# An even number of expert items, four of them behind the loop, and freed result buffers told to ScalarE by GpSimd

**Profile.** How to read it: one execution, slowest core, us unless ns; L and a number is a source line. 1 busy time by engine, 2 the same in 40 slices (tenths; PEclk the granted TensorE clock), 3 DMA queues, 4 the chain that set the end, 5 groups by cost and what they waited for, 6 DMA issues and landing times.

```text
span 1580.5 us, 29151 instructions
## 1 busy us (share of the span) xinstructions
PE 1490.0 (94%) x9554; PEld 1273.0 (81%) x9554; DVE 922.1 (58%) x1595; ACT 584.0 (37%) x1052; POOL 842.7 (53%) x697
## 2 busy tenths in 40 slices
PE   6999999999979999979999999999999999999980
PEld 5799989899834675758999888999998889999970
DVE  3332788787867866444555555555556555555642
ACT  6433545444444231102333333333333333333333
POOL 0332153360601313345667777777777777778751
PEclk9999999999989999999999999999999999999995
DMA  5389521112070011436999999999999999999956
GB/s 188 95 264 303 185 80 43 63 60 73 28 294 31 17 54 54 161 118 226 334 330 337 325 329 330 328 336 341 340 328 329 329 330 340 329 334 331 329 153 229
DMA packets 104441, 356.77 MB, mean 226 GB/s; under 512 B 28191, under 2 KB 38404, under 8 KB 83406
## 3 DMA queue, kind: packets, MB, share of 16 engines
q1 hardware_dynamic: 60622, 246.60, 41.8%
q0 software_dynamic: 43776, 109.63, 26.0%
HBM read 300.68 MB, written 73.91 MB: 237 GB/s over the span
## 4 chain that ended last, share of the span: by engine, by line
POOL 20%; issue 17%; DMA 14%; PE 3%; POOLq 2%; DVE 0%; ACT 0%; SPq 0%; ACTq 0%; DVEq 0%
POOL wi L1636 17%; DMA acc_rows<-YE,sia 13%; POOL acc_rows L1649 2%; PE gu L1697 2%; POOL acc_rows L1654 1%; DMA A<-acc_rows 1%; POOLq L1636 0%; DVE XS L1833 0%; POOLq L1671 0%; POOLq L1652 0%; PE ype L1719 0%; PE yrest L1708 0%; ACT WH L1765 0%; PE ype L1721 0%; PE ype L1720 0%
## 5 line engine op out<-in xcount | busy, mean ns | idle before, releaser
L1697 PE MATMUL gu<-XS,place 128*128 128x160 f32 x4160 | 582.0, 301 | 8.7 <-DVE XS L1833 5.0
L1697 PEld LDWEIGHTS gu<-XS,place 128*128 128x128 f32 x4160 | 576.6, 191 | 16.1 <-DVE XS L1833 5.9
L1636 POOL DMA_INDIRECT wi<-xn_rows,gi x320 | 412.1, 1288 | 109.1 <-issue 97.3
L1838 DVE TENSOR_TENSOR WL<-place,WH 128x2048 fp32r<-128x2048 f32 x65 | 149.1, 2294 | 329.1 <-ACT WH L1765 189.1
L1833 DVE STREAM_TRANSPOSE XS<-wi 128x1280 f32<-128x1280 f32 x65 | 166.0, 2554 | 9.0 <-DMA wi<-xn_rows,tables 5.7
L1649 POOL DMA_INDIRECT acc_rows<-YF,sib x65 | 105.5, 1623 | 95.7 <-ACT YF L1774 73.4
L1123 POOL DMA_INDIRECT slot_table<-pay,si x64 | 62.4, 975 | 171.3 <-DVEq L1432 156.4
L1769 ACT ACTIVATE SS<-gu 128x160 f32<-128x160 f32 x130 | 39.5, 304 | 274.8 <-PE gu L1697 217.5
L1765 ACT ACTIVATE WH<-place 128x2048 fp32r<-128x2048 f32 x65 | 124.2, 1910 | 0.5 <-issue 0.5
L1654 POOL DMA_INDIRECT acc_rows<-YE,sia x65 | 102.7, 1580 | 20.4 <-issue 19.6
L1719 PE MATMUL ype<-WH,hidh 128*128 128x512 f32 x260 | 108.8, 419 | 0.0
(11 more groups left out here) (297 smaller groups left out, 2521.7 us busy)
## 6 DMA issues: line engine op xcount, KB each, us to landing
place<-in_w_gate_e SPq DMA_DIRECT2D x65, 1024.0 KB
place<-in_w_up_e SPq DMA_DIRECT2D x65, 1024.0 KB
place<-in_w_down_e SPq DMA_DIRECT2D x65, 1024.0 KB
place<-in_w_in POOLq DMA_DIRECT2D x16, 512.0 KB, 7.1
late_parts<-wq_parts POOLq DMA_DIRECT2D x8, 1024.0 KB, 6.1
late_parts<-xn_parts POOLq DMA_DIRECT2D x8, 1024.0 KB, 6.1
wf_parts<-late_parts POOLq DMA_DIRECT2D x8, 1024.0 KB, 5.1
w_low<-late_parts POOLq DMA_DIRECT2D x8, 1024.0 KB, 5.1
```

What stands on the lines that cost most here:

```text
L1636: pool.indirect_dma_start(XQ[q][:, s * DQ:(s + 1) * DQ], None, quarters_d, bass.IndirectOffsetOnAxis(ap=index[s], axis=0), bounds_check=QU ...
L1697: last = pe.matmul(gu[f][:, k, :], raw[:, t, f * P:f * P + P], XS[:, q, t, :], start=(t == 0), stop=(t == KT - 1))
L1838: tt(WL[q][:, :], WR[q][2][:, :], WH[q][:, :].bitcast(F32), ALU.subtract).then_inc(s_dlo, 1)
```

**Old kernel.**

- median of three runs: 1589.62 us (1585.97 to 1590.12)
- the profiled execution's own time: 1582.39 us
- its span in the profile, first to last instruction: 1580.5 us
- mean granted TensorE clock: 0.98
- busy share of the span, PE, DVE, ACT, POOL: 94%, 58%, 37%, 53%
- items done (adds at L1649 and L1654): 65

**Task.**

```
flat_e = top_idx.reshape(-1)                 # 8192 (token, expert) pairs
counts = jnp.bincount(flat_e, length=N_EXPERTS)
...
xb = xt[tok_idx]                             # rows of one block of one expert
yb = swiglu(xb, w_gate_e[e], w_up_e[e], w_down_e[e])
return yb * g[:, None].astype(yb.dtype)
...
routed = jnp.zeros_like(xt).at[src_tok].add(y_rows.reshape(rows, d))
```

**Change tried.** Three edits that belong together.

1. The number of items. `twos` becomes 0, 2, 4, ... and the constant 30: `last` = 30 + ceil(x / 2), and the engines do 2·last + 4 items. For x = 0 that is 64 items, for x = 1 it is 66, for x = 2 also 66.
2. Four turns stand behind the loop in place of three. For x = 1 `last` is 31 before and after, so the loop has the same turns; the items behind it are 62 to 64 before and 62 to 65 after. SP issues three more weight loads, POOL two more adds (the gather of item 65 was already made), the other engines one more turn each.
3. ACT's wait in `add_index(n)` is no longer on `s_ad` but on a new semaphore `s_free`, for n + 1. POOL raises it by 2 at its start and by 1 each time it has passed its own wait at L1644 in `add_rows(m)`, m = 1, 2, ... (in place of an increment of another counter that it made there). So ACT goes on when POOL has passed the wait for 32·(n − 1), in the loop and behind it alike.

```
-            pool.iota(twos, [[2, 32]], base=1, ...)
+            pool.iota(twos, [[2, 32]], base=0, ...)
...
-            step(ts(K.pairs[:, :], pr, float(E_N // 2 - 1), None, ALU.add))
+            step(ts(K.pairs[:, :], pr, float(E_N // 2 - 2), None, ALU.add))
... SP
-            load(last * 2 + 2, 0, (2,))
+            load(last * 2 + 3, 1, (0, 1))
+            for q in two:
+                load(last * 2 + (q + 2), q, (2,))
-            sp.wait_ge(s_ad, last * 64 + 96)
+            sp.wait_ge(s_ad, last * 64 + 128)
... POOL, add_rows
                     pool.wait_ge(s_ad, n * 32)
-                    pool.sem_inc(turn["pool"], 1)
+                    pool.sem_inc(s_free, 1)
... POOL, start and end
+            pool.sem_inc(s_free, 2)
-            for q in two:
-                turn_(last, q, 1)
-            turn_(last + 1, 0, 0)
+            for k in two:
+                for q in two:
+                    turn_(last + k, q, 1)
... ACT
-            def add_index(q, n, added):
-                if added is not None:
-                    act.wait_ge(s_ad, added)
-                    act.sem_inc(turn["act"], 1)
+            def add_index(q, n):
+                act.wait_ge(s_free, n + 1)
+                act.sem_inc(turn["act"], 1)
-            with act.Fori(0, last - 1) as i:
+            with act.Fori(1, last) as i:
                 for q in two:
-                    turn_(i + 1, q, 3, i * 64 + (q + 1) * 32)
-            turn_(last, 0, 2, last * 64)
-            turn_(last, 1, 1, last * 64 + 32)
-            turn_(last + 1, 0, 0, last * 64 + 64)
+                    turn_(i, q, 3)
+            for q in two:
+                turn_(last, q, 2)
+            turn_(last + 1, 0, 1)
+            turn_(last + 1, 1, 0)
... PE and DVE
-            turn_(last, 0, 2)
-            turn_(last, 1, 1)
-            turn_(last + 1, 0, 0)
+            for q in two:
+                turn_(last, q, 2)
+            turn_(last + 1, 0, 1)
+            turn_(last + 1, 1, 0)
```

More of the change, by code:

```diff
@@ L1111, in _ @@
             pool.iota(pidx[:, :], [[0, 1]], base=-E_N, channel_multiplier=1, allow_small_or_imprecise_dtypes=True).then_inc(s_k, 1)
-            pool.iota(twos, [[2, 32]], base=1, channel_multiplier=0, allow_small_or_imprecise_dtypes=True).then_inc(s_k, 1)
+            pool.iota(twos, [[2, 32]], base=0, channel_multiplier=0, allow_small_or_imprecise_dtypes=True).then_inc(s_k, 1)
             pool.iota(pay[:, :, :, 0], [[P, TT], [0, TOPK]], base=0, channel_multiplier=1,
@@ L1556, in phase_experts @@
         s_g = K.s_g
-        s_ad = sem("rows_added")
+        s_ad, s_free = sem("rows_added"), sem("rows_free")
         s_xk = sem("x_turned")
@@ L1575, in pairs @@
         def pairs(engine):
-            return engine.value_load(K.pairs[0:1, 0:1], min_val=E_N // 2 - 1, max_val=LIMIT - 1)
+            return engine.value_load(K.pairs[0:1, 0:1], min_val=E_N // 2 - 2, max_val=LIMIT - 2)
         @block.sync
@@ L1680, in _ @@
                 pool.sem_inc(turn["pool"], 1)
-            pool.wait_ge(s_ad, last * 64 + 96)
+            pool.wait_ge(s_ad, last * 64 + 128)
             pool.sem_inc(turn["pool"], 1)
@@ L1779, in evict, with turn_ @@
                 act.activation(YE[q][:, 512 * g:512 * g + 512], yp[g][:, :], ACT.Copy, scale=K.gate[0][:, bass.ds(n, 1)]).then_inc(s_ya, 1)
-            def turn_(i, q, ahead, added):
+            def turn_(i, q, ahead):
                 n = i * 2 + q
@@ L1789, in turn_ @@
                 if ahead == 1:
-                    high_down(1 - q, n + 1, i + 2)
+                    high_down(1 - q, n + 1, i + (q + 1))
                 if ahead >= 1:
                     sigmoid(1, n + 1)
-                add_index(q, n, added)
+                add_index(q, n)
                 evict_rest(q, n)
@@ L1803, in _ @@
             for q in two:
-                turn_(0, q, 3, None)
-            with act.Fori(0, last - 1) as i:
+                turn_(0, q, 3)
+            with act.Fori(1, last) as i:
                 for q in two:
-                    turn_(i + 1, q, 3, i * 64 + (q + 1) * 32)
-            turn_(last, 0, 2, last * 64)
-            turn_(last, 1, 1, last * 64 + 32)
-            turn_(last + 1, 0, 0, last * 64 + 64)
+                    turn_(i, q, 3)
[3 more added lines that the diff above has]
+            turn_(last + 1, 1, 0)
             act.activation(rt[:, 0:1], K.eps[:, 0:1], ACT.Sqrt).then_inc(s_r, 1)
```

**After the run.** The kernel needs nearly the same time, 0.46% more.

| | before | changed |
|---|---|---|
| median, same chip, eight runs each | 1587.88 us | 1594.65 us |
| ratio | | 1.0046, 95% interval 1.0033 to 1.0060 |
| ratio in a second session, same kernel | | 1.0043, interval 1.0030 to 1.0057 |
| span of the profiled execution | 1580.5 us | 1590.0 us |

The change costs 7 us (0.46% and 0.43%). Forecast were 6, so the prediction held. What matters for the reader is how well its terms did: they were off by up to 2 us each, in opposite directions, and that their sum came out right to 0.1 us is luck.

A forecast was written before the change was run, and what follows sets the result against it. PE was taken to bound the loop, a serial chain of adds the part behind it. Terms −2.83 + 7.57 + 1.2 = +5.9, rounded to +6, gave 1589.62 + 6 = 1595.6 us, range 1592 to 1600.

The forecast's parts named there:

- 66 items: Item count: five large packets in item 64's adds mean one extra, so 66 items, one more than before.
- The price of item 65: Behind the loop: the empty item costs one link of 2.93 and a landing of 4.64, +7.57 us.
- The links: Behind the loop: three links between landing and next YE add shrink from 11.62 to 8.79 us, saving 2.83.
- Contention: Behind the loop: item 65's weight loads overlap the adds of items 61 and 62, +1.2 us.
- PE's part hidden: Behind the loop: PE's work for item 65 ends at 1548.0, under the adds, with about 5 us cover.
- The hop in the loop: In the loop: ACT's wait behind POOL's adds a semaphore hop of some 0.1 us, taken as 0.
- The last eviction sets the end: Rival, behind the loop: the last eviction, not the adds, sets the end; no change, 1589.6 us; chance 0.10.
- an item less: Rival: the large packets are no rows, so 64 items remain; about −10 us, 1579; chance 0.04.
- Contention in full: Rival: new loads keep items 61 and 62 at the loop's landing times; +9 to +13, about 1600; chance 0.13.
- The signs: Checks, including 66 adds, item 61's YE landing in 7 to 8 us, PE ending by 1553, its loop share 100.
- The range: Own range 1592 to 1600 us; outer bounds 1590.5 (lowest landing, no contention) and 1601 (contention in full).

The follow-up runs named there:

- experiment 1: The kernel before (65 items, three turns behind the loop) with only ACT's wait moved to the new semaphore s_free; ratio to before 0.9994.
- experiment 2: The kernel before (65 items), ACT still waiting on s_ad, but behind the loop for 32(n-1) in place of 32n; ratio to before 0.9993.
- 3: The changed kernel (66 items) without the new semaphore: ACT waits on s_ad for 32(n-1) everywhere; ratio to before 1.0041.
- experiment 5: The changed kernel with the three weight loads of item 65 left out, same waits and semaphores kept; ratio to before 1.0015.
- experiment 4: The changed kernel (66 items) with ACT waiting on s_ad, behind the loop for 32n as the kernel before did; ratio to before 1.0068.
- experiment 8: YE's add issued ahead of YF's: with 65 items and the new semaphore 0.9944 of before, on the changed kernel (66 items) 1.0003.
- experiment 7: The changed kernel with POOL's raise of s_free moved behind the issue of YF's add; ratio to before 1.0056.

**Why the prediction was right, step by step.**

- **66 items.** Right: POOL's adds stand in the profile 66 times on each line. The packets of the changed kernel show the argument again. The packets of item 64's two adds, 144 each, run from 1556 to 1561, and five of the 288 are large:

```profile
DMA packets 288, 0.02 MB, mean 5 GB/s; under 512 B 283, under 2 KB 283, under 8 KB 288
```

and in the stretch of item 65's two adds, 1561.5 to 1566, none:

```profile
DMA packets 288, 0.00 MB, mean 0 GB/s; under 512 B 288, under 2 KB 288, under 8 KB 288
```

- **The price of item 65**, 7.57. Too high by 1.9: the link was 2.95 (forecast 2.93), the landing 2.75 and not 4.64. Five rows against none make 1.5 us in the same kernel (4.27 against 2.75); I took the row of the nearly empty add for that of an empty one. The Trainium skill's fixed cost of about 2.0 us (DMA: Bandwidth & Descriptors, Anatomy of one DMA — SWDGE (gpsimd) path), which I set aside, was the nearer figure for an add that moves nothing; the measured 2.75 to 2.77, nine landings in seven profiles, decides.
- **The links**, −2.83. Measured −2.31 in the profile. One of the old links, item 63's, was not a link of ACT alone: it is 4.18 where its neighbours are 3.68 and 3.76, and in the second profile of before the chain runs into that YE through PE's products, late behind the gap and slow at first (yrest 1.93 us), and their eviction. So some 0.5 us of the gain (an estimate from these links) comes from closing PE's gap. The third new link, of item 64, is 3.35 and not 2.93 in the changed kernel, in the two kernels of experiments 1 and 2 and in those of 3 and 5; the changed kernel's chain shows 0.39 us of issue on POOL right behind its wait where the other links have 0.06 to 0.08. It goes with the third turn behind the loop and not with the item: with 68 items it is item 66's link that is 3.35. With the raise later it is 3.02. What causes it was not tried. Item 62 was evicted at 1525.4 to 1528.2, later than the 1519 to 1521 forecast (in before's time) even without the 4.5 us of shift, but still 6 us ahead of item 61's landing. That the gain is the links and not the 23.3 us of ACT's waits is shown by experiment 1.
- **Contention**, +1.2. Mis-sized: 1.4 to 3.1 us, as the landings of 7.8 to 9.5 in the five profiles with 66 items and the loads, less 6.39 in experiment 5, show; against the slowest landing of item 61 without these loads, 7.31 in experiment 2, the least is 0.5. The loads ended where they were forecast: 1525 in before's time is 1529.5 in the changed kernel's, which is 4.5 us later. The step that failed is the overlap: I let it cost part of 1.8 us, and the add's data came only when the loads were ending: its first packet ran at 1529.85, and the slices above fall off from 1530 on. That DMAs of all issuing engines interleave on the same 16 engines (the Trainium skill, DMA: Bandwidth & Descriptors, Issuing engines are not separate DMA queues) fits in that the adds and the loads share the engines, and says nothing of how much an add loses. Here item 61's YE packets ran behind the loads more than between them.
- **PE's part hidden.** Right with the new waits, the cover being 6 us (ACT's last eviction ends at 1555.2); experiment 4 and the 66-item kernel of experiment 8 show the two ways to lose it.
- **The hop in the loop**, 0. Nothing of it is seen in ten profiles and in experiment 7; under 1 us in all is not excluded. The loop's slack is used by other things than the hop.
- **The last eviction sets the end**, and **an item less**: refuted by the chain of experiment 1 and by the count. **Contention in full** came true by a third (3.2 of its 8.4 us): item 61 only, not item 62.
- **The signs.** By the letter three of them speak against the prediction. Item 61's YE landed in 9.47 and 8.64 us and not in 7 to 8. PE ended at 1553.7, after 1553; but item 61's products had started 4.5 us late, so in before's time that is 1549.2. PE was busy 199.55 us of one stretch of 200 in the loop, where before had 199.99, and 9 of 60 periods were above 12.70; this is of the size of the loop's scatter. The others came as stated: 66 adds, YF's starts of items 62 to 65 9.0, 9.4 and 7.2 us apart, short waits of ACT, the clock up to the end of PE's work.
- **The range.** Its bounds do not follow from its terms. With the landing at the lower bound and no contention the sum is −2.83 + 5.23 = 2.4 and gives 1592.0, as the own range says, not 1590.5; contention in full gives 1598.6 to 1602.8.

The sum came out at +5.94 for +5.9 because the errors of −1.9, +2.0, +0.5 and −0.6 cancel, by luck; what the prediction had right is the mechanism, a chain of adds that one more empty item lengthens by a link and a landing. What is left open: the ratios say +6.8 to +7.3, the tails +5.8 to +5.9; the 1 us between them lies inside the intervals and was not located.

The sign belongs to these inputs. With one extra the new count is one item higher. By the formulas it is one lower for an even number of extras (64 in place of 65, 66 in place of 67); no run here has such inputs.

**What to carry to other kernels.**

Behind a loop the bound can change: here PE sets the loop and a serial chain of accumulating DMAs the tail, so an item behind the loop costs a link and a landing (5.7 us empty) and inside it PE's 12.64. Look at such a chain for issue time that stands ahead of the long transfer; issuing the large add first took 8.9 us off the kernel before (and 7.9 against the new semaphore with the order kept, across two sessions), more than the 7 that the change had put on. And before reading a loop's few us off one pair of profiles, take a second pair: the loop scattered by 4 us, and the tail, which repeated to 0.4 us in two kernels, differed by 2.8 between two others that wait alike.

**What the runs showed of the hardware.**

An accumulating indirect DMA has 144 packets here, and with the DMA engines free the first of them runs 2.13 us after the start of its issue. One whose packets all fall out of bounds lands 2.75 us after that start, one with five rows of 4 KB in 3.9 to 4.7. One with 90 to 128 rows lands in 6.0 to 6.4 with the DMA engines free; two in experiment 2 took 7.31, with the end of a weight load beside it, and 7.79, which stays unexplained. Beside item 65's weight loads it took 7.8 to 9.5.
